# The cross-attention norm moved into the softmax's scale, squares added by VectorE, output banks set by transposes

## The diff under test

The norm ahead of the queries is no longer applied to the tokens: VectorE multiplies each new residual tile by the gain as soon as it is there, the parts for the query projection are made from that, and the inverse root per token enters the exponential's scale and the maximum. The sum of its squares comes after both chunks of the values. The squares of `x` and of the memory are added over the eight tiles by VectorE (for `x` in two halves), and TensorE only adds over partitions. For this VectorE makes its constants (`iota_f` to `job_e`) after the first norm, and ScalarE copies the two halves of the first weight chunk before and after the root. The residual goes into `y_ps` by transposes, with the calls of `set_out` placed between and halfway through the output chunks. ScalarE's last job is written out apart, with the load of the square root's table ahead of its last waits. The new `q_rms`, `q_scale` and `csum_b` (a tile of `lru_u`) hold small results; the third expert load waits for the last query chunk.

```diff
     + [("yb", i) for i in range(4)] + [("v", 0)] + [("ya", i) for i in range(4)]
-    + [("wo", i) for i in range(4)] + [("v", 1), ("sum_x1", 0), ("v", 2)]
+    + [("wo", i) for i in range(4)] + [("v", 1), ("v", 2), ("sum_x1", 0)]
     + [("q", i) for i in range(4)]
     + [("score", h) for h in range(HEADS)] + [("v", 3)]
...
-            split_w("cg", 0)
             a.wait_ge(consts, CONSTS)
             a.activation(fin[:, 2:3], ones[:, 0:1], ACT.Sqrt)
+            split_w("cg", 0, (0,))
             root(1, stat("sum_x2"))
+            split_w("cg", 0, (1,))
             split_x(lru_h, h_ready, h1_hi)
             a.wait_ge(mem_in, 16)
...
-                a.wait_ge(x1_ready, i + 1)
+                a.wait_ge(h_ready, KT + 2 * i + 2)
+                a.activation(h2_hi_tile[:, pr, :], scan_in[i], ACT.Copy).then_inc(h2_hi, 1)
                 a.activation(lru_a[:, pr, :], xT[:, pr, :], ACT.Square).then_inc(x1_sq, 1)
-                if i == 1:
-                    split_after("wo", 1)
+                if i in (1, 2):
+                    split_after("wo", i)
             a.activation(fin[:, 2:3], ones[:, 0:1], ACT.Sqrt)
-            split_after("wo", 2)
             split_after("wo", 3)
             copy_v(1)
-            root(4, stat("sum_x1"))
             split_after("v", 1)
-            split_x(lru_u, h_ready, h2_hi, start=KT)
-            a.activation(fin[:, 2:3], ones[:, 0:1], ACT.Exp)
+            root(4, q_rms[:])
+            a.activation(fin[:, 3:4], ones[:, 0:1], ACT.Exp)
             copy_v(2)
             split_after("v", 2)
             a.wait_ge(bup_in, 64)
...
                     split_after("q", i)
+            a.wait_ge(q_scaled, 1)
             for h in range(HEADS):
                 a.wait_ge(smax_ready, h + 1)
                 for t in range(TT):
                     a.activation(prob[:, h, t, :], ps("score", h)[:, t * T:(t + 1) * T], ACT.Exp,
-                                 bias=sm[:, 1, h, t:t + 1], scale=HD ** -0.5,
+                                 bias=sm[:, 1, h, t:t + 1], scale=q_scale[:, 0, t:t + 1],
                                  accum_out=sm[:, 2, h, t:t + 1]).then_inc(sexp_ready, 1)
             split_after("q", 3)
             copy_v(3)
...
-            with a.Fori(0, jobs) as j:
+            def finish_job(j, last):
                 a.wait_ge(gclip_ready, j + 1)
                 a.activation(sg, gc, ACT.Sigmoid, scale=SWIGLU_ALPHA).then_inc(sigm_ready, 1)
                 copy_tokens(j + 2)
+                if last:
+                    a.activation(fin[:, 2:3], ones[:, 0:1], ACT.Sqrt)
                 a.wait_ge(chunk_used, JOB_CHUNKS * j + (USED_BASE + JOB_CHUNKS))
                 a.activation(job_out, bank_g[:], ACT.Copy).then_inc(job_out_ready, 1)
-                copy_xg(j + 2)
-
-
-            a.activation(fin[:, 2:3], ones[:, 0:1], ACT.Sqrt)
+                if not last:
+                    copy_xg(j + 2)
+
+            with a.Fori(0, jobs - 1) as j:
+                finish_job(j, False)
+            finish_job(a.snap(jobs - 1), True)
             for t in range(TT):
...
+            for i in range(12):
+                nc.tensor.matmul(bank_a[:, 0:P], ones[:], ident[:], start=True, stop=True)
+            dst = product_bank("sum_x2")
+            for half in range(2):
+                pe.wait_ge(summed, half + 1)
+                last = nc.tensor.matmul(dst[:, 0:T], ones[:], csum[:] if half == 0 else csum_b, start=half == 0,
+                                        stop=half == 1)
+            last.then_inc(product, 1)
 
             for i in range(12):
                 nc.tensor.matmul(bank_a[:, 0:P], ones[:], ident[:], start=True, stop=True)
...
-                        sum_channels("sum_m2", lru_u, (m_sq, 1))
+                        sum_partitions("sum_m2", 3)
             for i in range(4):
                 project_parts("k", i, mem_parts, arrives=(lambda k: (mem_done, k + 1)) if i == 0 else None)
...
             project_v(1)
-            sum_partitions("sum_x1", 3)
             project_v(2)
-            for i in range(4):
-                project_parts("q", i, h2_parts, arrives=(lambda k: (h2_done, k + 1)) if i == 0 else None)
+
+            dst = product_bank("sum_x1")
+            pe.wait_ge(summed, 6)
+            for t in range(TT):
+                last = nc.tensor.matmul(dst[:, t:t + 1], csum[:, t * P:(t + 1) * P], ones[:, 0:1], start=True, stop=True)
+            last.then_inc(product, 1)
+            for i in range(4):
+                project_parts("q", i, h2_parts, arrives=(lambda k: (h2_done, k // 2 + 1)) if i == 0 else None)
             for h in range(HEADS):
                 dst = product_bank("score", h)
                 pe.wait_ge(q_ready, h + 1)
...
+                                                start=k % 4 == 0, stop=False, is_transpose=True,
+                                                skip_group_check=True)
                 if i % 2:
                     last.then_inc(y_set, 1)
                 for k in (2 * i, 2 * i + 1):
...
-                if i == 1:
-                    logitT_bank = product_bank("logitT")
-                if i >= 1:
-                    set_out(i - 1)
-            set_out(3).then_inc(product, 1)
+            project_parts("o", 0, attn_parts, arrives=lambda k: (at_done, k // 2 + 1))
+            project_parts("o", 1, attn_parts)
+            logitT_bank = product_bank("logitT")
+            set_out(0)
+            project_parts("o", 2, attn_parts, midway=lambda: set_out(1))
+            project_parts("o", 3, attn_parts, midway=lambda: set_out(2))
             dst = product_bank("logit")
-
             nc.tensor.matmul(dst[:, TT * P:TT * P + NE], ones[0:1, :], rb_row[:], start=True,
                              stop=True).then_inc(chunk_used, USED_BASE)
+            set_out(3).then_inc(product, 1)
             pe.wait_ge(logitT_ready, 1)
             for t in range(TT):
...
 
+            def sum_tiles(src, ready, n, dst=csum[:]):
+                v.wait_ge(ready, n)
+                nc.vector.reduce_sum(dst, src.rearrange("p k t -> p t k"), AX.X).then_inc(summed, 1)
+
+            sum_tiles(lru_a[:, 0:HALF, :], x_sq, 1)
+            v.wait_ge(par_in, 16)
+            lam_in = par[:, :, P_LAM:P_LAM + 2]
+            nc.vector.scalar_tensor_tensor(lam_ps[:, 0], lam_in, -1.0, lam_in, ALU.mult, ALU.min).then_inc(lam_abs, 1)
+            sum_tiles(lru_a[:, HALF:KT, :], x_sq, 2, csum_b)
+            variance("sum_x2")
+            inverse_root(1, "sum_x2")
+            rms_parts(lru_h, xT, stat("sum_x2"), P_MIX_G, h1_parts, h1_hi, h1_done)
+
             v.wait_ge(consts, CONSTS)
             step(nc.vector.tensor_copy(iota_f[:], iota_i[:]))
             step(nc.vector.tensor_scalar(iota_c[:], iota_f[:], float(CAP), float(CAP), ALU.is_ge, ALU.mult))
@@ -1103,20 +1131,7 @@
             step(nc.vector.tensor_scalar(sel_base[64:P, :], sel_base[64:P, :], -64.0, None, ALU.add))
             for r in range(MAX_ROUNDS):
                 step(nc.vector.tensor_copy(job_e[:, NE * r:NE * (r + 1)], iota_f[:, 0:NE]))
-
-            v.wait_ge(par_in, 16)
-            lam_in = par[:, :, P_LAM:P_LAM + 2]
-            nc.vector.scalar_tensor_tensor(lam_ps[:, 0], lam_in, -1.0, lam_in, ALU.mult, ALU.min).then_inc(lam_abs, 1)
-            for half in range(2):
-                v.wait_ge(x_in[half], 16)
-            variance("sum_x2")
-            inverse_root(1, "sum_x2")
-            rms_parts(lru_h, xT, stat("sum_x2"), P_MIX_G, h1_parts, h1_hi, h1_done)
-
-            def sum_tiles(src, ready, n):
-                v.wait_ge(ready, n)
-                nc.vector.reduce_sum(csum[:], src.rearrange("p k t -> p t k"), AX.X).then_inc(summed, 1)
-
+            sum_tiles(lru_u[:, :, :], m_sq, 1)
             v.wait_ge(lam_exp, 1)
             step(nc.vector.tensor_scalar(lam_ps[:, 1], lam[:, 2], 2.0, None, ALU.add))
             step(nc.vector.reciprocal(lam_ps[:, 1], lam_ps[:, 1]))
...
 
-            residual("wo", x1_ready)
+            def h2_lo(i):
+                lo_part(h2_lo_tile, scan_in[i], h2_hi_tile, slice(2 * i, 2 * i + 2), (h2_hi, i + 1), h2_done)
+
+            def times_gain_x1(i):
+                v.wait_ge(x1_ready, i + 1)
+                for m in range(2):
+                    k = 2 * i + m
+                    nc.vector.tensor_scalar(scan_in[i][:, m, :], xT[:, k, :], par[:, k, P_XA_G:P_XA_G + 1], None,
+                                            ALU.mult).then_inc(h_ready, 1)
+                if i == 3:
+                    h2_lo(2)
+                    h2_lo(3)
+                elif i > 0:
+                    h2_lo(i - 1)
+
+            residual("wo", x1_ready, times_gain_x1)
             sum_tiles(lru_a[:, :, :], x1_sq, 4)
-            variance("sum_x1")
-            inverse_root(4, "sum_x1")
-            rms_parts(lru_u, xT, stat("sum_x1"), P_XA_G, h2_parts, h2_hi, h2_done)
+            wait_product(v, "sum_x1")
```

(55 more changed lines are left out.)

## What the kernel has to compute

```python
def rms_norm(x, g):
    return x * lax.rsqrt(jnp.mean(x * x, axis=-1, keepdims=True) + NORM_EPS) * g

x = x + parallel_mixer(rms_norm(x, norm_mix_g), ...)        # RG-LRU branch, conformer branch, gates, w_out

def memory_cross_attention(h, mem_n, w_q, w_kv, w_o):       # 4 heads of 256
    q = (h @ w_q).reshape(B, S, XA_HEADS, XA_HEAD_DIM)
    k, v = jnp.split(mem_n @ w_kv, 2, axis=-1)              # k, v then reshaped to heads
    s = jnp.einsum('bshd,bmhd->bhsm', q, k) * (XA_HEAD_DIM ** -0.5)
    p = jax.nn.softmax(s, axis=-1)
    return jnp.einsum('bhsm,bmhd->bshd', p, v).reshape(B, S, D_MODEL) @ w_o

x = x + memory_cross_attention(rms_norm(x, norm_xa_g), rms_norm(mem, norm_mem_g), w_q, w_kv, w_o)
x = x + moe_ffn(rms_norm(x, norm_ffn_g), ...)               # top 4 of 32 experts, clamped SwiGLU
return rms_norm(x, final_norm_g)
```

## The kernel as it stood

| what | value |
| --- | --- |
| time, median of 3 (lowest to highest) | 1297.29 us (1297.09 to 1298.1) |
| time of the profiled execution | 1295.41 us |
| its span | 1293.7 us |
| PE busy | 1222.5 us, 94% |
| VectorE busy | 434.7 us, 34% |
| ScalarE busy | 344.7 us, 27% |
| GpSimd busy | 258.5 us, 20% |
| DMA, expert stage | 423 GB/s, busy share 1.00 (376 to 760 us); 421 GB/s, 0.99 (760 to 1284 us) |
| PE and VectorE busy, 26.5 to 139 us | 112.5 and 110.6 us of 112.5 |
| granted TensorE clock | 0.997 |

### Profiler output for the unedited kernel

The page is one execution under the profiler, slowest core; times in us unless marked ns, Lnnn a source line. Parts: engine busy times, 40 slices in busy tenths (PEclk is TensorE's granted clock), DMA queues, the critical chain, the costliest instruction groups (busy, mean ns, idle before and its releaser), DMA issues.

```text
span 1293.7 us, 16707 instructions
## 1 busy us (share of the span) xinstructions
PE 1222.5 (94%) x6770; PEld 640.4 (50%) x6770; DVE 434.7 (34%) x904; ACT 344.7 (27%) x522; POOL 258.5 (20%) x121
## 2 busy tenths in 40 slices
PE   7999999989989999999999999999999999999996
PEld 6999999989943333333333333333333333333332
DVE  6999699453432111112111121111111122111112
ACT  6675597446321111111111111111111111111111
POOL 5998676876400000000000000000000000000000
PEclk9999999999999999999999999999999999999999
DMA  6765444774699999999999999999999999999995
GB/s 234 215 197 184 160 152 142 264 241 131 268 386 428 429 403 429 429 427 429 429 428 429 428 428 429 428 429 428 430 428 428 429 429 428 429 430 428 428 430 216
DMA packets 88459, 463.49 MB, mean 358 GB/s; under 512 B 9378, under 2 KB 62754, under 8 KB 63714
## 3 DMA queue, kind: packets, MB, share of 16 engines
q1 hardware_dynamic: 87986, 461.65, 87.7%
q10 hardware_dynamic: 432, 1.26, 0.3%
HBM read 461.84 MB, written 1.05 MB: 358 GB/s over the span
## 4 chain that ended last, share of the span: by engine, by line
PE 60%; DMA 25%; DVE 11%; ACT 3%; issue 1%; SPq 0%; DVEq 0%; ACTq 0%
PE bank L1013 23%; PE bank L799 18%; DMA after_val<-in_exp_w_up 13%; PE bank L1036 12%; DMA ring<-in_exp_w_up 11%; PE y_ps L976 2%; PE bank L1026 1%; DVE sig L1436 1%; DVE sig L1439 1%; DVE sig L1433 1%; DVE sig L1434 1%; ACT lru_a L730 1%; PE bank L956 1%; PE bank L970 1%; DMA ring<-in_w_in 1%
## 5 line engine op out<-in xcount | busy, mean ns | idle before, releaser
L1013 PE MATMUL bank<-ring,lru_a 128*64 128x512 f32 x1248 | 278.0, 595 | 22.8 <-DMA ring<-in_exp_w_up 19.0
L474 POOL TENSOR_TENSOR w_lo<-ring,w_hi 128x1024 fp32r<-128x1024 f32 x104 | 252.7, 2463 | 86.9 <-ACT w_hi L492 63.0
L1013 PEld LDWEIGHTS bank<-ring,lru_a 128*64 128x64 f32 x1248 | 87.6, 137 | 203.9 <-issue 160.8
L1433 DVE TENSOR_SCALAR sig<-bank 128x512 f32<-128x512 f32 x32 | 22.1, 692 | 476.1 <-PE bank L1013 476.1
L799 PE MATMUL bank<-x_hi,w_hi 128*128 128x256 f32 x576 | 162.1, 281 | 6.9 <-DVE mid_lo L1086 3.5
L799 PE MATMUL bank<-x_hi,w_lo 128*128 128x256 f32 x576 | 160.7, 279 | 0.0
L1036 PE MATMUL bank<-ring,lru_a 128*64 128x512 f32 x656 | 145.9, 595 | 0.0
L738 ACT ACTIVATE sg<-sig 128x512 f32<-128x512 f32 x32 | 20.3, 633 | 469.7 <-DVE sig L1433 469.7
L799 PEld LDWEIGHTS bank<-x_hi,w_hi 128*128 128x128 f32 x576 | 108.3, 188 | 9.1 <-issue 3.7
L799 PEld LDWEIGHTS bank<-x_hi,w_lo 128*128 128x128 f32 x576 | 108.0, 188 | 0.1
L799 PE MATMUL bank<-h_lo,w_hi 128*128 128x256 f32 x384 | 107.7, 280 | 0.0
(11 more groups left out here) (266 smaller groups left out, 1463.0 us busy)
## 6 DMA issues: line engine op xcount, KB each, us to landing
ring<-in_exp_w_up SPq DMA_DIRECT2D x78, 2048.0 KB, 31.8
ring<-in_exp_w_down SPq DMA_DIRECT2D x41, 2048.0 KB, 35.2
after_glu<-in_exp_w_up SPq DMA_DIRECT2D x16, 2048.0 KB, 30.6
after_xT<-in_exp_w_up SPq DMA_DIRECT2D x16, 2048.0 KB, 31.7
after_val<-in_exp_w_up SPq DMA_DIRECT2D x16, 2048.0 KB, 33.2
ring<-in_w_in SPq DMA_DIRECT2D x24, 1024.0 KB, 5.2
after_glu<-in_exp_w_down SPq DMA_DIRECT2D x8, 2048.0 KB, 34.9
after_xT<-in_exp_w_down SPq DMA_DIRECT2D x7, 2048.0 KB, 35.3
```

The costliest lines, as they stand in the source:

```text
L474: pool.tensor_tensor(w_lo[n % PRE_SLOTS][:, ks, :], pre_slot[n % PRE_SLOTS][:, ks, :], w_hi(n)[:, ks, :], ALU.subtract).then_inc(w_lo_read ...
L1013: last = nc.tensor.matmul(dst[CAP * half:CAP * (half + 1), :], xg[:, k % 4, CAP * (k // 4):CAP * (k // 4 + 1)], w[:, 2 * F * row + col + 5 ...
L1433: nc.vector.tensor_scalar(gc, bank_g[:], LIMIT, None, ALU.min).then_inc(gclip_ready, 1)
```

## On the chip

The kernel needs nearly the same time, 0.22% less.

The changed kernel took 1295.54 us (median of 12 runs, 1293.53 to 1298.45) beside 1298.48 us for the kernel before (12 runs, 1295.42 to 1299.78). The ratio is 0.9978 (95% interval 0.9969 to 0.9988), 2.9 us less. So the two spans are the same, and the traces alone hide the gain.

What follows compares the result with a forecast made beforehand. TensorE was taken to bound the kernel up to 376 us, with VectorE as full during the convolutions, then expert loads on DMA. Terms -3.5 - 0.9 - 0.9 + 2.3 = -3.0 took 1297.3 to 1294.3 us, range 1291 to 1298.5.

Steps and rivals of the forecast that it cites:

- TensorE's three pauses of 3.5 us ahead of the queries go: Ahead of the queries: with the gain alone applied, low parts are ready during the value chunks, so TensorE's waits vanish, -3.5 us.
- +2.3 us for the start in all: At the start: net charge for VectorE's sums and postponed constants, with TensorE going on at about 27.5 to 29 us.
- its other side: Convolutions' and gates' hand-overs: VectorE's lag also stalls TensorE by some 5 us, giving 1299.5 us; no separate chance given.
- The 0.5 us that the earlier variance of `x` might have given: At the start: the variance of `x` begins at about 11.6 instead of 12.11 us, -0.5 us at best.
- The end and the setting: Earlier output setting and router products, -0.9 us; at the end, the square no longer waits for its table load, -0.9 us.
- the first part arrives at the end one for one: Up to 376 us: whatever the first part gains or loses shows fully at the kernel's end.

## Looking back

### Why the prediction came out right, and which of its terms did not

The forecast was 1294.3 us, 3.0 us less than the kernel before; measured were 1295.54 beside 1298.48, 2.9 us less. The total held by luck: two terms missed by about 2 us each, in opposite directions. The 1.2 us between 1294.3 and 1295.54 are those by which the twelve executions of the kernel before lie above the first three (1297.3), from which the forecast started. The gain is clear of noise but small: 0.12 to 0.31%, so whether it is more than 0.2% is not settled.

**What made the kernel faster.** The gain lies in the middle. With the norm taken out of the way of the queries, and nothing else changed but the start of one expert load, the kernel took 1292.33 us, ratio 0.9957, 5.6 us less. The step "TensorE's three pauses of 3.5 us ahead of the queries go" was right in its mechanism: no such wait is in the changed kernel's trace, since the low parts are made from the gained residual and are done at 281.4 us, with the queries' products starting at 290.2. The pauses came from three subtractions for the low parts that took VectorE 2.19 to 2.45 us each beside a busy GpSimd, where the same instruction took 0.41 us with GpSimd idle; the new ones, twice as wide and with a source in PSUM, took 0.68 us beside a busy GpSimd. How much of the gain is this, and how much the norm's place, was not tried apart.

The term's size was too small. By the traces the query products end 4.1 to 4.3 us earlier; I put the 0.6 to 0.8 us beyond the waits down to TensorE's three restarts, which was not measured apart. And in one of three profiles the old pauses were followed by the lower clock: a second profile of the kernel before, with the same three waits, had the clock at 0.50 and 0.65 of full behind them, where the first had 1.00, and the query products took 23.8 us instead of 21.5. Taking the pauses away removes that too; without them the clock there was 1.00 in all five profiles. The one profile that the forecast was made from was an execution 3 us below the median, in which the clock had held. The Trainium skill ("TensorE: Matmul & The Clock Gate", What's actually happening) says that a gate halves TensorE's clock according to how busy it has been; the two profiles agree on the two levels, and show that the same pauses may or may not bring it about.

**What the start cost.** The new start has VectorE add the squares of `x` and of the memory over the tiles, and make its constants behind the first norm. The step "+2.3 us for the start in all" was mis-sized: with the old start put back and the rest left as changed, the kernel took 1290.59 us, ratio 0.9943 against 0.9978, so the new start costs 4.5 us. The intervals of the two ratios leave some 2 us to either side; in the traces TensorE is 4.6 us later with the new start, both at the merge gates' second chunk and at the first score product. The forecast had the time at which TensorE goes on nearly right (28.8 us, forecast 27.5 to 29, before 26.5). It then took what else might come late to be small, and kept a loss of some 5 us there for its other side (1299.5 us, by its own sum 1299.3, and outside its range). The 0.5 us that the earlier variance of `x` might have given did not come: 0.17 us of it was there, and the first chunk started at 16.68 us, before at 16.62.

In the trace TensorE stood 5.0 us for the memory's sum, went on 2.3 us late, needed 2.3 us more at the lower clock, and was 4.6 us late by the merge gates. That clock is not the cause by itself. With the pause filled by idle products the clock stayed at 1.00 and the kernel took the same time (1295.86 us, ratio 0.9976), because VectorE, which has next to no slack until 147 us (110.6 us busy of 112.5 in the kernel before), was 7 us late with the memory's variance; ScalarE stood 7.7 us for it with the weight copies behind it in its order, and TensorE waited for the weights instead (1.5 us in two waits).

Part of it is the reduction over the memory's eight tiles (3.75 us of VectorE): with this sum alone back on TensorE the ratio was 0.9964. By the ratios about 1.8 us of the 4.5 are that sum and 2.7 us the rest of the new start; by the traces (TensorE's place at the merge gates and at the scores) 2.5 to 3.0 us are the sum and 1.5 to 2.1 us the rest. The intervals allow either.

No run takes the rest apart, but the trace with the memory's sum back on TensorE points at the constants: the norm of `x` ends at the same time as with the old start, so the two sums of `x` hold nothing up there, and VectorE is then late with the memory's variance by 4.7 us, 2.4 us for the constants and 2.2 us for two short instructions behind them (1.71 and 0.84 us instead of 0.17 and 0.18), of which the first had run while GpSimd was idle and now ran while it worked.

**The end and the setting.** The forecast had 0.9 us for each. The square root's table, loaded inside the last job, gave 0.83 us in the trace: right. Transposing the residual into the output, and doing it earlier, moved the end of the router's first products about 0.5 us forward, and 0.75 us if counted from the first score product. But from there to the first expert product the changed kernel needed 64.3 us against 64.0, with the clock at 0.72 and 0.50 where it had been 1.00 and 0.76. In the kernel with only the memory's sum put back on TensorE the same stretch took 63.3 us (373.64 less 310.39), and its windows show about as much time lost to the clock as those of the kernel before (0.76 and 0.68 from 370 to 376 us):

```profile
367.00:370.00 3.00, 1.88 (x6) 0.74 (x8) 2.69 (x16) 0.00 (x0) 0.00 (x0) 0.62 1.00 423
370.00:373.00 3.00, 2.31 (x13) 0.92 (x9) 0.94 (x3) 0.60 (x2) 0.00 (x0) 0.82 1.01 431
```

(The number before the last two is the granted clock.) So at a like clock the setting gave some 0.75 us of the 0.9, and in the changed kernel's profile the clock took it back. Why the clock falls sooner there stays open. Both parts together, put alone on the kernel before, measured 1.6 us (0.3 to 2.9); 1.8 us was forecast.

**Does it add up?** 5.6 + 1.6 - 4.5 = 2.7 us, beside 2.9 measured for all together. As the 4.5 us were themselves found from the 2.9, what is tested is that the middle (5.6) and the setting with the end (1.6), each alone, make up the 7.4 us of both together on the old start: 7.2.

**That the first part arrives at the end one for one** was right. From the first expert product to the end of the span the eight traces have 916.2 to 917.8 us, whatever came before, while that product itself starts anywhere between 372.8 and 380.7 us; it holds to within these 1.6 us.

What stays open is how often the clock falls behind the old pauses. Three profiles with the old middle were taken and one showed it; that this accounts for the distance between the traces' 4.1 to 4.3 us and the measured 5.6 us fits, but is not shown. Of the executions without a profile only the mean granted clock is known, not where it fell: it was 0.994 or less in 18 of 33 of the kernel before, and in 1 of 5 with the middle alone changed. Where it was 0.997, two executions of the kernel before (one of them the profiled one) took 1295.4 and 1295.6 us and three with the middle changed 1292.2 to 1292.8, about 3.2 us less, close to the forecast's 3.5. The interval of the 5.6 us is 3.9 to 7.3.

### What to carry to other kernels

Moving a sum from TensorE to VectorE is paid by the engine without slack: here 2.5 us of TensorE (a sum of 3.72 us made into one of 1.22) were exchanged for 3.75 us of VectorE, and a part of the bill came through ScalarE, which waits in its own order with other engines' weights behind it. Look, for each instruction that is moved, at what stands behind its consumer in the same queue. An engine that already has the result can be late for another reason: here VectorE turned to the memory's sum 4.9 us after TensorE had it, as its instructions for a parameter of the recurrence stood first; putting the variance ahead of them was not tried. Where a per-token scale can be applied after a product, taking it from in front of the product is worth a try; here that gave 5.6 us. And where a profiled execution lies off the kernel's median, take a second profile before pricing terms of 2 us from it: here the same three pauses cost 3.5 us in one profile and 5.8 us with the clock behind them in the other.

### What was not expected of the hardware

- Two executions of one program, with the same three pauses of 0.5, 1.5 and 1.5 us, got a granted clock of 1.00 and of 0.50 behind them. The lower one cost 2.3 us within 22 us of work.
- VectorE's conversion of 128x128 integers took 3.52 us at 2.72 us of the kernel before, ending just after GpSimd's filling of two ring slots (2.62 to 6.17 us), and 0.22 us in the changed kernel, where it runs at 21.4 us. So the constants were dearer in their old place, 5.7 us of VectorE against 2.4 us; but there VectorE had nothing else to do, and in the new place they stand ahead of work that others wait for. The Trainium skill ("Trainium Architecture — The Big Picture", What this means for kernel authors) calls the port pair that VectorE and GpSimd share an exclusive lock; the two durations fit that.
- The residual's transposes ran as half as many passes as the products with the identity: 4 in 0.66 us for one pair of tiles instead of 8 in 1.16 us.
